# A second unit for the first routed place: 256 rows for one expert in layer 0's loop

**Profile.** One profiled execution on the slowest core, in us unless ns is written; L12 is line 12 of the kernel. 1 busy time (PEld: TensorE's weight loads), 2 busy tenths in 40 slices (PEclk: granted clock), 3 DMA queues, 4 the chain that ended last, 5 costly groups with the idle time before them and its releaser, 6 DMA issues.

```text
span 1901.7 us, 19093 instructions
## 1 busy us (share of the span) xinstructions
PE 1599.7 (84%) x6726; PEld 752.4 (40%) x6727; DVE 594.8 (31%) x1446; ACT 320.2 (17%) x710; POOL 279.8 (15%) x307
## 2 busy tenths in 40 slices
PE   2999879999999999999997285987987978888780
PEld 1445334544444444444443143544433333333330
DVE  1123454553222222222221374545211211112116
ACT  1222322101111111111111022421111111111110
POOL 1011120001211111111111230000111111111103
PEclk9999989999999999999998687998988989999995
DMA  9554655407899999999996566125799999999976
GB/s 380 206 203 174 243 209 207 161 33 270 348 415 418 409 411 406 389 398 389 377 388 253 198 199 231 67 90 221 308 421 420 407 420 418 411 411 398 414 290 201
DMA packets 128305, 580.59 MB, mean 305 GB/s; under 512 B 24497, under 2 KB 50290, under 8 KB 71122
## 3 DMA queue, kind: packets, MB, share of 16 engines
q1 hardware_dynamic: 90738, 466.28, 61.1%
q0 software_dynamic: 33936, 103.54, 14.5%
q10 hardware_dynamic: 3536, 9.54, 1.3%
HBM read 568.72 MB, written 48.30 MB: 324 GB/s over the span
## 4 chain that ended last, share of the span: by engine, by line
PE 76%; issue 8%; DVE 7%; DMA 5%; ACT 1%; SPq 1%; ACTq 1%; POOL 0%; DVEq 0%; POOLq 0%
PE bank L1833 33%; PE bank L1841 16%; PE bank L1580 14%; PE bank L1821 4%; PE bank L1749 2%; DVE ring L1158 2%; DMA mods<-in_w_mod 2%; PE bank L1595 2%; DMA ring<-in_w_in 2%; PE bank L1546 2%; PE bank L1846 1%; PE bank L1704 1%; DMA expert_rows<-arena,row_idx 1%; PE bank L1739 1%; DMA ring<-expert_rows 1%
## 5 line engine op out<-in xcount | busy, mean ns | idle before, releaser
L1833 PE MATMUL bank<-ring,arena 128*64 128x512 f32 (+1 forms) x2064 | 631.0, 632 | 98.5 <-issue 88.3
L1833 PEld LDWEIGHTS bank<-ring,arena 128*64 128x64 f32 (+1 forms) x2064 | 238.8, 161 | 431.2 <-issue 429.9
L1841 PE MATMUL bank<-ring,arena 128*64 128x512 f32 (+1 forms) x1032 | 310.2, 603 | 1.4 <-ACT arena L1001 0.8
L1580 PE MATMUL bank<-ring,arena 128*128 128x512 f32 (+3 forms) x720 | 285.7, 553 | 19.9 <-ACT arena L880 9.5
L1448 DVE TENSOR_TENSOR arena<-arena,bank 128x256 f32<-128x256 f32 x83 | 35.0, 421 | 649.1 <-PE bank L1833 562.2
L759 POOL DMA_INDIRECT arena<-h_d,row_idx x84 | 99.4, 1183 | 926.7 <-PE bank L1821 770.5
L1580 PEld LDWEIGHTS bank<-ring,arena 128*128 128x128 f32 x720 | 133.7, 196 | 159.6 <-issue 131.1
L1841 PEld LDWEIGHTS bank<-ring,arena 128*64 128x64 f32 (+1 forms) x1032 | 108.4, 154 | 139.2 <-issue 137.6
L996 ACT ACTIVATE arena<-bank 128x256 f32<-128x256 f32 x83 | 31.8, 383 | 653.7 <-PE bank L1833 653.7
L1595 PE MATMUL bank<-ident,arena 128*128 128x128 f32 (+1 forms) x382 | 60.5, 295 | 76.0 <-issue 34.6
L1433 DVE TENSOR_SCALAR arena<-bank,listed 128x512 f32<-128x512 f32 x83 | 62.3, 751 | 197.2 <-PE bank L1841 197.2
(11 more groups left out here) (201 smaller groups left out, 1040.3 us busy)
## 6 DMA issues: line engine op xcount, KB each, us to landing
ring<-in_w_gate SPq DMA_DIRECT2D x129, 1024.0 KB, 10.1
ring<-in_w_up SPq DMA_DIRECT2D x129, 1024.0 KB, 20.3
ring<-in_w_down SPq DMA_DIRECT2D x129, 1024.0 KB, 23.5
mods<-in_w_mod POOLq DMA_DIRECT2D x41, 1024.0 KB, 4.9
ring<-expert_rows SPq DMA_DIRECT2D x18, 1024.0 KB, 8.8
ring<-in_w_out SPq DMA_DIRECT2D x2, 4096.0 KB, 15.2
arena<-expert_rows SPq DMA_DIRECT2D x6, 1024.0 KB, 6.5
ring<-in_w_in SPq DMA_DIRECT2D x1, 4736.0 KB, 34.4
```

The costliest lines, as they stand in the source:

```text
L1580: mm = pe.matmul(b[:, 0:cols], lhs(k), rhs(k), start=(k == 0), stop=(k == n - 1))
L1833: mm = pe.matmul(split(bank[part, :], (2, FE)), x_gT[:, x, k, part], slot_gu(w)[:, :, k, :], start=(k == 0), stop=(k == DK - 1))
L1841: mm = pe.matmul(banks[6 + c][part, :], hid_T[:, x, k, part], slot_dn(w)[:, k, 512 * c:512 * c + 512], start=(k == 0), stop=(k == 1))
```

**Old kernel.**

| What | Value |
| --- | --- |
| Time, median of 3 (lowest to highest) | 1906.55 us (1900.59 to 1908.68) |
| The profiled execution: its time, its span | 1903.51 us, 1901.7 us |
| Busy share of the span: TensorE, VectorE, ScalarE, GpSimd | 84%, 31%, 17%, 15% |
| Units in the loop: layer 0, layer 1 | 49, 34 |
| Gathers (L759), of both layers | 84 |
| Loads of `in_w_gate` (two of shared experts, experts and extra blocks) | 129 |
| Extra block's gather, 1030.0 to 1036.5 us: packets, of them under 512 B, moved | 151, 142, 0.04 MB |
| TensorE busy, 700 to 800 us and 800 to 900 us | 97.93 and 96.29 of 100 us |
| DMA share and rate, 480 to 500 us | 0.90, 362 GB/s |
| DMA share and rate, 600 to 700 us | 1.00, 411 GB/s |
| `ring<-in_w_in` of layer 1 | 4736 KB |

**Task.**

```python
def moe_ffn(h, w_router, router_bias, w_gate, w_up, w_down, w_sh_gate, w_sh_up, w_sh_down):
    idx, wts = route(h, w_router, router_bias)      # 8 experts of 64 for each token
    ...
    def run_step(args):
        src_s, exp_s, w_s = args
        xb = h[src_s]
        a = jnp.einsum('nmd,ndf->nmf', xb, w_gate[exp_s])
        b = jnp.einsum('nmd,ndf->nmf', xb, w_up[exp_s])
        y = jnp.einsum('nmf,nfd->nmd', jax.nn.silu(a) * b, w_down[exp_s])
        return y * w_s[..., None]
    ...
    routed = jax.ops.segment_sum(y.reshape(n_rows, -1), src, num_segments=T)
    shared = (jax.nn.silu(h @ w_sh_gate) * (h @ w_sh_up)) @ w_sh_down
    return routed + shared
```

**Patch.** In layer 0, place 4 has two units one after the other, the first for rows 0 to 127 of its expert and the second for rows 128 to 255. The second loads no weights: it uses the slot that the first one used. Place 8, which takes that slot next, waits for the second. An extra block is now told by its first row instead of a number of half tiles, for which VectorE has three more small operations ahead of the table in each layer. Layer 1's units stay as they are.

```diff
     for size in sizes:
         todo.append(tuple(range(n, n + size)))
+        if n == FIXED and active_tiles(layer) == TILES:
+            todo.append((n,))
         n += size
     return todo
...
+def first_row(layer, i):
+    todo = expert_units(layer)
+    return P if i and todo[i] == todo[i - 1] else 0
+
+def fresh(layer, i):
+    return () if first_row(layer, i) else expert_units(layer)[i]
+
 def capacities(layer):
-    return [P // len(ns) for ns in expert_units(layer) for n in ns]
+    rows = [0] * EXPERTS
+    for ns in expert_units(layer):
+        for n in ns:
+            rows[n] += P // len(ns)
+    return rows
...
                 def refill_down(i):
-                    for n in todo[i]:
+                    for n in fresh(l, i):
...
                 for i in range(n_units):
-                    for n in todo[i]:
+                    for n in fresh(l, i):
...
                 def make_g(i):
-                    es = todo[i]
+                    es, lo = todo[i], first_row(l, i)
...
-                                             slots_iota[:, 0:n].unsqueeze(1).unsqueeze(1).broadcast_to(shape),
+                                             slots_iota[:, lo:lo + n].unsqueeze(1).unsqueeze(1).broadcast_to(shape),
...
                         linked(dve.tensor_reduce(table[:, 2:3], ends[:, 64:128], AX.X, ALU.add))
+                        linked(dve.tensor_tensor(ends[:, 0:64], ends[:, 0:64], steps[:, l, :], ALU.mult))
+                        linked(dve.tensor_reduce(filled, ends[:, 0:64], AX.X, ALU.add))
                         linked(dve.tensor_scalar(table[:, 1:2], table[:, 1:2], float(EXPERTS - 1), None, ALU.min))
                         linked(dve.tensor_scalar(table[:, 2:3], table[:, 2:3], -1.0, lane[:, 0:1], ALU.mult, ALU.add))
-                        dve.tensor_scalar(table[:, 2:3], table[:, 2:3], 1.0, 1.0, ALU.add, ALU.max).then_inc(S["table_ready"], 1)
+                        linked(dve.tensor_scalar(table[:, 2:3], table[:, 2:3], float(P), float(capacities(l)[0]), ALU.mult, ALU.add))
+                        linked(dve.tensor_tensor(table[:, 2:3], table[:, 2:3], filled, ALU.add))
+                        dve.tensor_scalar(table[:, 2:3], table[:, 2:3], 0.0, float(TOKENS - P), ALU.max, ALU.min).then_inc(S["table_ready"], 1)
```

More of the change, by code:

```diff
@@ L124, in unit_of @@
     return {n: i for i, ns in enumerate(expert_units(layer)) for n in ns}
-def capacities(layer):
-    return [P // len(ns) for ns in expert_units(layer) for n in ns]
+def first_row(layer, i):
[3 more added lines that the diff above has]
+    return () if first_row(layer, i) else expert_units(layer)[i]
+def capacities(layer):
+    rows = [0] * EXPERTS
[3 more added lines that the diff above has]
+    return rows
 def wanted_ranks(layer):
[L135 to L138, removed]
+    rows, fixed = capacities(layer), list(range(FIXED))
+    others = sorted(range(FIXED, EXPERTS), key=lambda n: (-rows[n], n))
+    places = fixed + others if rows[0] == P else others + fixed
     return {n: rank for rank, n in enumerate(places)}
@@ L345, in build @@
         order_row = sb("order_row", [1, EXPERTS], I32)
-        half_row = sb("half_row", [1, DEPTH * EXPERTS], I32)
+        steps = sb("steps", [P, DEPTH, EXPERTS])
         wanted = sb("wanted", [P, DEPTH, EXPERTS])
@@ L433, in build @@
         over = small[0:EXPERTS, 145:145 + TILES]
+        filled = small[:, 149:150]
         ends = cmp_a.rearrange("p a b c -> p (a b c)")
@@ L564, in _ @@
             for dst, name in ((ident, "k_ident"), (strict, "k_strict"), (slots_iota, "k_iota"), (ends_rhs, "k_ends"),
-                              (lane, "k_lane"), (tie, "k_tie"), (half_row, "k_half")):
+                              (lane, "k_lane"), (tie, "k_tie")):
                 sp.dma_start(dst[:, :], a[name]).then_inc(const_in, 16)
-            for dst, name in ((wanted, "k_wanted"), (fills, "k_fills"), (key_of, "k_key_of")):
+            for dst, name in ((wanted, "k_wanted"), (fills, "k_fills"), (key_of, "k_key_of"), (steps, "k_steps")):
                 sp.dma_start(dst[:, :, :], a[name]).then_inc(const_in, 16)
@@ L1463, in block_of, with block_list @@
                     return (dve.value_load(extra_row[0:1, bass.ds(o + MAX_EXTRA, 1)], min_val=0, max_val=EXPERTS - 1),
-                            dve.value_load(extra_row[0:1, bass.ds(o + 2 * MAX_EXTRA, 1)], min_val=1, max_val=TILES - 1))
+                            dve.value_load(extra_row[0:1, bass.ds(o + 2 * MAX_EXTRA, 1)], min_val=0, max_val=TOKENS - P))
                 dve.wait_ge(S["extra_ready"], 1)
                 n_extra = dve.value_load(extra_row[0:1, 0:1], min_val=0, max_val=MAX_EXTRA)
[L1468 to L1473, removed]
+                e_first, lo_first = block_of(0)
+                def block_list(o, e, lo):
+                    ins = dve.tensor_tensor(one_hot[:, 0, 0:N, :], slots_iota[:, bass.ds(lo, P)].unsqueeze(1).broadcast_to([P, N, P]),
                                             posm[:, 0:N, bass.ds(e, 1)].broadcast_to([P, N, P]), ALU.is_equal)
@@ L1495, in _ @@
                 with dve.If(n_extra > 0):
-                    block_list(0, e_first, k_first)
+                    block_list(0, e_first, lo_first)
                 y_drain(n_units - 1)
@@ L1955, in shape_constants @@
         "k_fills": fills,
+        "k_steps": np.tile(np.diff(caps, append=caps[:, -1:])[None], (P, 1, 1)),
         "k_key_of": key_of,
@@ L1968, in shape_constants @@
     }
-    out = {k: np.ascontiguousarray(v.astype(f)) for k, v in out.items()}
-    out["k_half"] = np.ascontiguousarray((caps < P).astype(np.int32).reshape(1, -1))
-    return out
+    return {k: np.ascontiguousarray(v.astype(f)) for k, v in out.items()}
 def kernel(**inputs):
```

**Outcome.** Run time went down by 0.59%.

| | Kernel before | Changed kernel |
| --- | --- | --- |
| Median of 7 runs | 1901.85 us | 1892.73 us (1884.5 to 1899.06) |
| Changed to before, 95% interval | | 0.9941 (0.9913 to 0.9969) |
| Span of the profiled execution | 1901.7 us | 1890.9 us |
| Units of layer 0, extra blocks | 49, 1 | 50, 0 |

The changed kernel is faster by 0.59%, some 11 us. The runs of one kernel spread over 8 to 20 us, so a gain is not read from single spans here; stretches inside the traces are compared instead.

A forecast was written before the change was run, and what follows sets the result against it. Layer 0's loop was taken as bound by TensorE, weights close behind, with a serial extra block after it. 11.6 + 1.2 - 22.2 = -9.4 us, up to 1 us more given back, made about 1896.5 us, between 1888 and 1905.

The forecast's parts named there:

- The added unit: Layer 0's loop: one more single unit, needing no weights, adds its period of 11.6 us.
- under 1 us given back: Layer 0's loop: later waits for weights return under 1 us of the added unit, as weight slots were already full.
- The longer table: VectorE's table, lengthened by short operations: costs about 1.2 us over both layers.
- The stretch behind the loop: Behind layer 0's loop: block and half-clock stretch go, reads start 26.7 us earlier, 4.5 us lost again; gain 22.2 us.
- two terms: Behind layer 0's loop: last scatter takes 8.6 us rather than 2.6; remaining input weights, some 1.9 MB, cost reads 4.5 us.
- strongest way to the other side: Layer 0: overflow not in place 4, so block stays and added unit is pure cost, 1919 us; chance of slower 0.09.

**Why the prediction was right in the sum, and where its steps failed.**

The forecast was 1896.5 us, some 10 us or 0.5% under the 1906.55 us known of the kernel before; beside a kernel before of 1901.85 us the changed kernel measured 1892.73 us, 0.9941 of it or some 11 us less.

**The main cause.** The time fell because the extra block no longer runs alone between layer 0's loop and the reads of its results, and because the wait ahead of it, for the buffer that the loop's last unit also used, went with it. Behind the loop this gave 23.5 us, and the added unit took 11.8 us of them back. A kernel with the added unit that still runs the block for the rows above 128 is at 1.0001 of the kernel before, the changed kernel at 0.9941, and layer 1's first transposes come 60.3 us and 48.4 us behind the loop's second-last down products. So with 50 units the block itself is worth 11.9 us; the other 11.6 us came from the buffer, as told below.

**The added unit: right.** 11.6 us were forecast, with under 1 us given back. The loop grew by 11.8 us; another empty unit on top lengthened it by 11.3 us and took the time to 0.9996 of the kernel before. A unit costs its period with nine rows, or with none, since the products are issued for all 128.

**The longer table: right in size.** 1.2 us were estimated over both layers. 0.9 us are seen ahead of layer 0's loop; in layer 1 the traces separate nothing.

**The stretch behind the loop: right in the sum, wrong in two terms.** A gain of 22.2 us was forecast, and it is 23.5 us up to layer 1's first transposes. That the last scatter would be issued 6.5 us behind the second-last down products, as in layer 1, was right (1034.14 to 1040.63). The forecast then let this scatter take 8.6 us again, as a load of 4.85 MB was to run beside it. It took 3.0 us (1040.63 to 1043.58), so the reads of results began 9.5 us behind the second-last down products and not 15.6. The load was issued ahead of the scatter, as forecast, but moved its data behind it. The DMA queues (packets, MB, share of 16 engines) show it, q0 the scatter's and q10 the load's, from 1036.5 to 1040.0 us in the kernel before and then from 1040.2 to 1043.6 us in the changed kernel:

```profile
q10 hardware_dynamic: 151, 0.72, 64.4%
...
q0 software_dynamic: 144, 0.24, 19.2%
q10 hardware_dynamic: 9, 0.04, 8.9%
```

On the other side the load was to cost the reads 4.5 us, for 1.9 MB still to come, and it cost 8.8 us (19.4 us to the first sum, against 10.6 before), since nearly all of it was still to come. In the changed kernel with the load issued behind these reads the wait was 10.4 us. That the two errors nearly cancelled is in part luck and in part one cause: what the load didn't move before the reads it had to move beside them. The first sum came 28.9 us behind the second-last down products, where the forecast's terms make 30.7. In the kernel with one more empty unit the load's data did go ahead of the scatter: its reads began after 15.5 us, as forecast, and its first sum came after 27.7 us.

**What the forecast did not see: the block was dear only at an odd number of units.** It took the 42.3 us from the second-last down products to the first read as the price of a block. Its strongest way to the other side was that the block would stay and the added unit be pure cost, at 1919 us (12.5 us more, 12.8 by its own terms). The kernel that adds the unit and keeps the block measured 1.0001, not 1.0066. The block puts its results into the first of two buffers, and so did the last of 49 units; VectorE held the block until the last scatter had landed, 8.61 us of the chain of waits. An added unit moves the last unit to the other buffer and frees the block, which pays for the unit. In the forecast for the changed kernel this did no harm, since that kernel has neither block nor wait. With the kernel before changed in the block's buffer alone, the time was 0.9945 of it (0.9919 to 0.9971), as low as with the studied change. So the 23.5 us behind the loop are two nearly equal parts: 11.6 us that hang on the wait for a buffer (9.1 us of it the block's earlier start), which needed no second unit, and 11.9 us of the block, which the unit replaces at 11.8 us. The net gain is the size of the wait.

**The spans.** At layer 1's first transposes the changed kernel's profiled run led by 14.1 us, of which about 3 us are an earlier start of layer 0's experts that another execution needn't have, and at the end by 10.8 us. About half of that loss came in layer 1's last unit: its gate and up products took 8.78 us where the kernel before shows 7.09 us. Both figures occur in both traces in this loop. So it is luck that the difference of these two spans, 10.8 us, is near the 11.2 us of the timing.

**What to carry to other kernels.**

Before a serial tail is moved into a loop, read what its first instruction waits for. A tail that always takes buffer 0 of two is cheap or dear by whether the loop's count is even or odd, and to choose its buffer by the count costs nothing. Price an added or removed stage with its neighbours: here the added unit by itself left the time as it was, taking the block out after it was worth 12 us, and the repaired wait by itself gave as much as the change, so the terms can't be added one by one. Where two transfers share the engines, forecast the end of both together rather than which of the two suffers.

**What the runs showed of the hardware.**

How a large load and small reads share the DMA engines was more uneven than expected. In the changed kernel from 1050 to 1057 us, with both under way, the DMA queues (packets, MB, share of 16 engines), q10 the load of the input weights and q1 the reads of result rows:

```profile
q10 hardware_dynamic: 487, 2.31, 82.4%
q1 hardware_dynamic: 489, 0.50, 20.7%
```

The two queues moved as many packets each, but the load's have 2.31 MB / 487 = 4.7 KB and the reads' 0.50 MB / 489 = 1.0 KB, so the load moved 4.6 times the bytes. It was issued 3.4 us ahead of the reads and was in after 18.8 us, and VectorE's first sum waited 19.4 us. The Trainium skill, "DMA: Bandwidth & Descriptors", section "Queues, rings and completion order", says that each engine takes turns between its queues packet by packet, and the trace agrees with it: 487 packets against 489. No run here changed the packet size alone.

The issue of the same load by ScalarE's queue took 2.54 us in the changed kernel (2.52 us in its second trace, 2.42 us in the kernel with both the added unit and the block) and 0.43 us in the kernel before, in the one with the block in the other buffer and in the one with one more empty unit. Where it was long, the scatter issued some 0.4 us later had landed 2.8 to 3.8 us after its issue; where it was short, a scatter issued 0.5 to 0.8 us later took 7.9 to 8.6 us. What makes the issue long or short, and whether it is the cause of the order, stays open.
